# The last expert pair of a mixture-of-experts block added by TensorE, the read-back queued behind the last weights, and small head loads moved

**Profile.** One profiled execution on the slowest core, in us unless ns is written; L12 is line 12 of the kernel. 1 busy time (PEld: TensorE's weight loads), 2 busy tenths in 40 slices (PEclk: granted clock), 3 DMA queues, 4 the chain that ended last, 5 costly groups with the idle time before them and its releaser, 6 DMA issues.

```text
span 1658.9 us, 18167 instructions
## 1 busy us (share of the span) xinstructions
PE 1402.1 (85%) x7823; PEld 809.9 (49%) x7823; DVE 507.2 (31%) x858; ACT 171.7 (10%) x314; POOL 312.0 (19%) x261
## 2 busy tenths in 40 slices
PE   7999999999999995899887887887787787787781
PEld 7887544455655443455444444444444444444440
DVE  2789993445542124311111111111111111111113
ACT  3003213211110000000000000000000000000001
POOL 2587203433330000011010010010010000000001
PEclk9999999999999997899999999999999999999996
DMA  6211221111113634799999999999999999999963
GB/s 213 84 69 52 74 78 51 51 51 52 51 51 134 236 133 184 287 425 422 425 425 425 424 424 424 426 425 426 425 424 425 426 425 427 424 426 424 427 270 156
DMA packets 67999, 464.40 MB, mean 280 GB/s; under 512 B 15013, under 2 KB 23513, under 8 KB 43343
## 3 DMA queue, kind: packets, MB, share of 16 engines
q1 hardware_dynamic: 57216, 452.55, 66.1%
q0 software_dynamic: 10304, 10.53, 1.8%
q10 hardware_dynamic: 399, 0.16, 0.0%
HBM read 467.37 MB, written 20.97 MB: 294 GB/s over the span
## 4 chain that ended last, share of the span: by engine, by line
DMA 46%; PE 46%; DVE 3%; POOL 3%; issue 1%; ACT 1%; ACTq 0%; SPq 0%; POOLq 0%; DVEq 0%
DMA arena<-w_ed 23%; DMA arena<-w_eg 14%; PE PS L586 14%; DMA arena<-w_eu 8%; PE PS L773 7%; PE PS L526 6%; PE PS L788 4%; PE PS L603 3%; PE PS L715 3%; POOL arena L1087 2%; PE PS L646 2%; PE PS L500 1%; PE PS L766 0%; DMA arena<-hn_rows,idx_pair 0%; PE PS L673 0%
## 5 line engine op out<-in xcount | busy, mean ns | idle before, releaser
L773 PE MATMUL PS<-arena 128*64 128x256 f32 x4096 | 497.2, 394 | 101.6 <-DMA arena<-w_eg 81.5
L773 PEld LDWEIGHTS PS<-arena 128*64 128x64 f32 x4096 | 302.3, 136 | 298.7 <-issue 133.3
L788 PE MATMUL PS<-arena 128*64 128x512 f32 x1024 | 234.9, 600 | 66.6 <-DMA arena<-w_ed 66.6
L586 PE MATMUL PS<-arena 128*128 128x512 f32 x576 | 255.3, 600 | 0.7 <-ACT arena L905 0.7
L1627 DVE COPY arena<-PS 128x256 f32<-128x256 f32 x64 | 27.2, 425 | 558.9 <-PE PS L782 558.9
L1161 POOL DMA_INDIRECT y_rows<-arena,to_rows x64 | 63.9, 998 | 707.7 <-ACT arena L1018 699.3
L788 PEld LDWEIGHTS PS<-arena 128*64 128x64 f32 x1024 | 79.9, 137 | 193.7 <-issue 191.0
L586 PEld LDWEIGHTS PS<-arena 128*128 128x128 f32 x576 | 109.6, 193 | 132.4 <-issue 130.3
L1284 DVE SCALAR_TENSOR_TENSOR arena<-arena 128x512 f32<-128x512 f32 x240 | 169.0, 784 | 0.0
L526 PE MATMUL PS<-arena 128*128 128x264 f32 x608 | 136.0, 387 | 1.4 <-ACTq L921 1.4
L526 PEld LDWEIGHTS PS<-arena 128*128 128x128 f32 x608 | 115.5, 190 | 21.7 <-ACTq L921 1.8
(11 more groups left out here) (206 smaller groups left out, 855.4 us busy)
## 6 DMA issues: line engine op xcount, KB each, us to landing
arena<-w_eg SPq DMA_DIRECT2D x64, 2048.0 KB, 47.5
arena<-w_eu SPq DMA_DIRECT2D x64, 2048.0 KB, 46.9
arena<-w_ed SPq DMA_DIRECT2D x64, 2048.0 KB, 47.1
arena<-w_in SPq DMA_DIRECT2D x10, 2048.0 KB, 7.8
arena<-w_in SPq DMA_DIRECT2D x8, 1024.0 KB, 12.1
arena<-w_pw SPq DMA_DIRECT2D x2, 2048.0 KB, 8.5
arena<-w_out SPq DMA_DIRECT2D x2, 2048.0 KB, 17.3
arena<-y_rows SPq DMA_DIRECT2D x8, 512.0 KB, 7.2
```

Source lines behind the costliest of these rows:

```text
L586: t = pe.matmul(PS[:, b, :], w[:, k, P * c:P * c + P], moving[:, k, 0:T], start=(k == 0), stop=(k == KT - 1))
L773: t = pe.matmul(PS[CAP * g:CAP * g + CAP, bank, 256 * a:256 * a + 256], xv[:, k, col0:col0 + CAP], w[:, k, g], start=(k == 0), stop=(k == ...
L788: t = pe.matmul(PS[CAP * g:CAP * g + CAP, 6 + e, :], hT[e][:, j % 2, j // 2, :], w[:, j, 512 * g:512 * g + 512], start=(j == 0), stop=(j = ...
```

**Old kernel.**

| what | us |
|---|---|
| median of 3 runs | 1665.55 |
| lowest and highest | 1661.64, 1666.45 |
| the profiled execution | 1660.69 |
| its span in the trace | 1658.9 |
| first matmul of the first projection | 20.76 |
| first gate matmul of the experts | 673.68 |
| last down product of expert 63, start | 1619.51 |
| read-back of y, first issue | 1627.01 |
| last norm on VectorE, start (1.28 us long) | 1650.46 |
| TensorE busy, share of the span | 85% |

**Computes.**

```python
def reference(x, ...):
    h = concat([meta, x])                       # 528 x 1024
    hn = rmsnorm(h, norm1_g)
    proj = hn @ w_in                            # q, k, v, gates, convolution inputs
    ...                                         # gated linear attention and causal convolution
    h = h + (g_a * branch_a + g_b * branch_b) @ w_out
    y = hier_moe(rmsnorm(h, norm2_g), ...)      # w_gate, w_up: 64 x 1024 x 512; w_down: 64 x 512 x 1024
    h = h + y
    return rmsnorm(h, final_norm_g)[:, 16:, :]

def hier_moe(xt, ...):
    # top-1 group of 8, then top-2 of its 8 experts; weights = g_w * top_p
    # expert e, for the tokens that chose it:
    #     y = (silu(x @ w_gate[e]) * (x @ w_up[e])) @ w_down[e]
    return einsum('tk,tkd->td', weights, y_slot)
```

**Change tried.** Results of the last two experts (62 and 63) are no longer scattered. Two matrices, `spread[0]` and `spread[1]`, hold for each of their slots the routing weight in the column of its token; TensorE multiplies them with the evicted results, and adds the second expert's rows of `y_rows` through a diagonal of the routing weights (`diag_w`), in the same PSUM banks. VectorE adds the first expert's rows and then the PSUM sum. Since rows of tokens that chose the last pair are no longer written, `y_rows` is cleared early in the kernel (eight stores of 512 KB). The read-back is issued once experts 0 to 61 are stored and 185 matrices are used, in the queue behind the last loads, with the final norm's vector among it. The buffers at the end move to other slots. At the head, ScalarE issues only the load of the first norm's vector; the eight other small loads go to SyncE's queue behind the first chunk, and their turn on TensorE goes behind the first projection pair. Semaphores of the three norms are shared. In `slots_by_row(3, ...)` a two-column product finds the routing weight of each slot of the last pair.

```diff
...
         ysb = [view(MID + D + 512 * i, 512) for i in range(2)]
-        fgb = wslot[3][:, 0:D]
-        yt = [view(HNT + 8192 + D * i, D) for i in range(4)] + [view(RING + D * i, D) for i in range(4)]
-        fin = [view(RING + 4096 + D * i, D) for i in range(NT)]
+        C_SLOT, Y_SLOTS, F_SLOT, OVER_SLOTS = 182 % NSLOTS, (183 % NSLOTS, 184 % NSLOTS), 185 % NSLOTS, (190 % NSLOTS, 191 % NSLOTS, 189 % NSLOTS)
+        spread = [wslot[C_SLOT][:, 512 * e:512 * e + 512] for e in range(2)]
+        diag_w = wslot[C_SLOT][:, 1024:1536].rearrange("p (i t) -> p i t", i=NT)
+        token_no = wslot[C_SLOT][:, 1536:2048]
+        fgb = wslot[C_SLOT][:, 2048:3072]
+        yt = [wslot[Y_SLOTS[i // 4]][:, D * (i % 4):D * (i % 4) + D] for i in range(8)]
+        fin = [wslot[F_SLOT][:, D * i:D * i + D] for i in range(NT)]
+        y_over = wslot[188 % NSLOTS][:, 0:512]
+        last_wgt = view(PRM + 264, 16, "p (c e) -> p c e", c=2 * NT)
+        last_tok = view(PRM + 280, 2)
+        last_w = view(PRM + 282, 2)
...
             sp.dma_start(ring[0][:, :, ga:gb], gates).then_inc(sem("chunk_loaded0"), 16)
+            cwr = conv_w.rearrange("t (c p) -> (t c) p", p=P)
+            for dst, src in ((prow[:, 0, :], cwr[0:P]), (prow[0:120, 1, :], cwr[P:248]), (prow[R_GLA:R_GLA + 8, 2, :], gla_norm_g),
+                             (prow[R_CB:R_CB + 8, 2, :], conv_b), (prow[R_LG:R_LG + 8, 2, :], conv_ln_g),
+                             (prow[R_LB:R_LB + 8, 2, :], conv_ln_b), (prow[R_BG:R_BG + 16, 2, :], b_gate),
+                             (prow[R_BD:R_BD + 4, 2, :], b_decay)):
+                sp.dma_start(dst, src).then_inc(sem("prow_loaded"), 16)
             chunk(1)
...
                 chunk(n)
+                if n == 6:
+                    y_clear = y_d.rearrange("(a p g) c -> a p (g c)", p=P, g=2)
+                    sp.wait_ge(sem("const_ready"), 5)
+                    for a in range(8):
+                        sp.dma_start(y_clear[a], view(QE, D)).then_inc(sem("y_cleared"), 16)
                 if n == C_PW + 1:
...
                 sp.nop()
-            sp.wait_ge(sem("weights_used"), 3 * NE - 8)
-            sp.dma_start(fgb, final_g.partition_broadcast(P)).then_inc(sem("fg_loaded"), 16)
-            sp.wait_ge(sem("weights_used"), 3 * NE)
-            sp.wait_ge(sem("y_stored0"), 16 * NE // 2)
-            sp.wait_ge(sem("y_stored1"), 16 * NE // 2)
+            sp.wait_ge(sem("weights_used"), 185)
+            sp.wait_ge(sem("y_stored0"), 16 * (NE // 2 - 1))
+            sp.wait_ge(sem("y_stored1"), 16 * (NE // 2 - 1))
             y_of = y_d.rearrange("(k i p g) c -> k i p (g c)", k=2, i=NT, g=2)
...
                     sp.dma_start(yt[2 * i + k], y_of[k, i]).then_inc(sem(f"y_back{i}"), 16)
+                if i == 0:
+                    sp.dma_start(fgb, final_g.partition_broadcast(P)).then_inc(sem("fg_loaded"), 16)
             for i in range(NT):
...
                     pe.wait_ge(sem("prm_ready"), 1)
-                    pe.wait_ge(sem("xT_taken"), 2)
+                    pe.wait_ge(sem("xT_taken"), 3)
                 for k in range(KT):
...
                 t.then_inc(sem("xT_done"), 1)
-            turn_x(0)
-            pe.wait_ge(sem("prow_loaded"), 16 * 9)
-            for a, (r0, n) in enumerate(((0, P), (P, 120), (PB, R_END))):
-                t = pe.transpose(PS[:, 7, r0:r0 + n], prow[0:n, a, :], ident[0:n, 0:n])
-            t.then_inc(sem("prm_turned"), 1)
-            for pos in range(1, NT + 1):
+            pe.wait_ge(sem("const_ready"), 1)
+            pe.wait_ge(sem("norm1_loaded"), 16)
+            pe.transpose(PS[:, 7, PB:PB + 8], prow[R_N1:R_N1 + 8, 2, :], ident[0:8, 0:8]).then_inc(sem("prm_turned"), 1)
+            for pos in range(NT + 1):
                 turn_x(pos)
...
             t.then_inc(sem("pair_done"), 1)
+            pe.wait_ge(sem("prow_loaded"), 16 * 8)
+            for a, (r0, n) in enumerate(((0, P), (P, 120), (PB, R_END))):
+                t = pe.transpose(PS[:, 7, r0:r0 + n], prow[0:n, a, :], ident[0:n, 0:n])
+            t.then_inc(sem("prm_turned"), 1)
             for n in range(4):
...
                         proj528(w, slice(P * c, P * c + P))
+                    if c:
+                        pe.wait_ge(sem("prm_taken"), 1)
                     proj528(w, slice(256 + P * c, 256 + P * c + P))
...
             slots_by_row(1, OR, AB, NE).then_inc(sem("idx_done"), 1)
+            pe.wait_ge(sem("last_wgt_ready"), 1)
+            slots_by_row(3, OR, last_wgt.rearrange("p c e -> p (c e)"), 2).then_inc(sem("last_w_done"), 1)
             def turn_rows(rows):
...
                     pe.wait_ge(sem(f"h_ready{e}"), n // 2)
+                if n == 1:
+                    pe.wait_ge(sem("last_w_taken"), 1)
                 w = slot_ready(pe, "g", n)
...
                 pe.nop()
+            pe.wait_ge(sem("combine_ready"), 1)
+            pe.wait_ge(sem("y_taken0"), NE // 2)
+            pe.wait_ge(sem("y_taken1"), NE // 2)
+            for i in range(NT):
+                for e in range(2):
+                    for g in range(2):
+                        pe.matmul(PS[:, 2 * i + g, :], spread[e][CAP * g:CAP * g + CAP, P * i:P * i + P], ysb[e][CAP * g:CAP * g + CAP, :],
+                                  start=(e == 0), stop=False)
+                pe.wait_ge(sem(f"y_back{i}"), 32)
+                for g in range(2):
+                    t = pe.matmul(PS[:, 2 * i + g, :], diag_w[:, i, :], yt[2 * i + 1][:, 512 * g:512 * g + 512], start=False, stop=True)
+                t.then_inc(sem("combined"), 1)
         @block.scalar
...
             link = linker(act, "act_order")
-            cwr = conv_w.rearrange("t (c p) -> (t c) p", p=P)
-            for dst, src in ((prow[:, 0, :], cwr[0:P]), (prow[0:120, 1, :], cwr[P:248]),
-                             (prow[R_N1:R_N1 + 8, 2, :], norm1_g), (prow[R_GLA:R_GLA + 8, 2, :], gla_norm_g),
-                             (prow[R_CB:R_CB + 8, 2, :], conv_b), (prow[R_LG:R_LG + 8, 2, :], conv_ln_g),
-                             (prow[R_LB:R_LB + 8, 2, :], conv_ln_b), (prow[R_BG:R_BG + 16, 2, :], b_gate),
-                             (prow[R_BD:R_BD + 4, 2, :], b_decay)):
-                act.dma_start(dst, src).then_inc(sem("prow_loaded"), 16)
+            act.dma_start(prow[R_N1:R_N1 + 8, 2, :], norm1_g).then_inc(sem("norm1_loaded"), 16)
             for i in ORDER1:
...
                             act.wait_ge(sem("acc_done"), a_tasks.index(("o", c - 2)) + 1)
+                        act.wait_ge(sem("y_cleared"), 128)
                         act.activation(elast[c], Bf[:, :, P * c + P - 1:P * c + P], ACT.Exp, scale=-1.0 / TAU)
...
             pool.wait_ge(sem("to_rows_ready"), 1)
+            pool.wait_ge(sem("y_cleared"), 128)
             for i in range(NPAIR):
...
                     gather(i + 2)
-                scatter(2 * i)
-                scatter(2 * i + 1)
+                if i + 1 < NPAIR:
+                    scatter(2 * i)
+                    scatter(2 * i + 1)
+            pool.wait_ge(sem("weights_used"), 183)
+            pool.iota(token_no, pattern=[[1, T]], base=0, channel_multiplier=0, allow_small_or_imprecise_dtypes=True).then_inc(sem("token_no_ready"), 1)
             pool.wait_ge(sem("over_ready"), 1)
...
                 pool.wait_ge(sem("weights_used"), 3 * NE)
-                pool.wait_ge(sem("y_stored0"), 16 * NE // 2)
...
                 m.then_inc(sem("xT_taken"), 1)
-            dve.wait_ge(sem("const_ready"), 1)
+            dve.wait_ge(sem("prm_turned"), 1)
+            dve.tensor_copy(prm[:, PB:PB + 8], PS[:, 7, PB:PB + 8]).then_inc(sem("prm_ready"), 1)
+            dve.wait_ge(sem("prm_ready"), 1)
             mean_square(0)
...
             scales(1)
-            dve.wait_ge(sem("prm_turned"), 1)
-            link(dve.tensor_copy(prm[:, 0:PB + R_END], PS[:, 7, 0:PB + R_END]))
-            dve.nop().then_inc(sem("prm_ready"), 1)
             mean_square(3)
...
             mean_square(4)
-            take_x(2)
             take_x(1)
             scales(4)
+            take_x(2)
             take_x(3)
             take_x(4)
+            dve.wait_ge(sem("prm_turned"), 2)
+            dve.tensor_copy(prm[:, 0:PB], PS[:, 7, 0:PB])
+            link(dve.tensor_copy(prm[:, PB + 8:PB + R_END], PS[:, 7, PB + 8:PB + R_END]))
+            dve.nop().then_inc(sem("prm_taken"), 1)
             link(dve.tensor_scalar(prm[:, 0:PB], prm[:, 0:PB], 0.5, None, ALU.mult))
...
             tt(wgt[1], wgt[0], m4[3], ALU.mult)
+            tt(last_wgt, A8[:, :, NE - 2:NE], each(view(PRM, 8), 2), ALU.mult)
+            dve.nop().then_inc(sem("last_wgt_ready"), 1)
             def indices(bank, n):
...
             dve.nop().then_inc(sem("to_rows_ready"), 1)
+            link(dve.tensor_copy(last_tok, tok[:, NE - 2:NE]))
+            dve.wait_ge(sem("last_w_done"), 1)
+            dve.tensor_copy(last_w, PS[:, 3, 0:2]).then_inc(sem("last_w_taken"), 1)
             def overflow_places():
...
```

(91 more changed lines are left out.)

**Forecast.** The prediction took the experts' stage as bound by the weight stream, with a serial tail behind it. Tail 7.5 us, head 1 us and clears and two-column product 0 gave 8.5 us off 1665.55: 1657 us, range 1651.5 to 1661.5.

**Outcome.** Change in run time: -0.61%.

The changed kernel took 1654.29 us (median of 4 runs) beside 1666.0 us for the kernel before in the same rounds: a ratio of 0.9939, interval 0.9922 to 0.9957. The profiled execution took 1654.16 us, its span 1652.4 us.

A forecast was written before the change was run, and what follows sets the result against it.

The forecast's parts named there:

- The main cause: Behind the last weight: last pair's scatter off the path, y read back as the weight stream runs dry; 7.5 us less.
- The predicted term: Tail behind the last weight: last norm ends at about 1644 us instead of 1651.7, put at 7.5 us less.
- the DMA engine that is done last: Tail read-back: this engine still moves its sixteenth of 4.5 MB, about 12 us; last tile pair lands at about 1631 us.
- TensorE's sums: Tail: six products of 0.44 us per row tile, the first done at about 1626.5 us, ahead of VectorE.
- The adds on VectorE: Tail: a 1.30 us add becomes one of about 1.23 from PSUM; rounds no cheaper, first two adds run while data arrive.
- The issue of the read-back: Tail: the read-back's issue waits for the store of expert 61, at about 1607 us, still ahead of 1619.
- The head: Kernel start: ScalarE no longer issues nine small loads ahead of its table load, transposes are moved; counted as 1 us less.
- The way to the slower side: Clearing y holds up the w_in chunk, starving TensorE some 12 us: about 1669 us; slower overall was given 0.05.

**Why the prediction was right, and what it mis-sized.**

**The main cause holds.** The prediction put the gain behind the last weight: the scatter of the last pair off the path, and the read-back of y running while the weight stream runs dry. That is where it was made. The stretch from the start of expert 63's down product to the end of the last norm fell from 32.2 to 25.1 us, in the changed kernel, in its repetition and in the kernel with the tail of the change alone, which by itself took 6.4 us off (ratio 0.9962, interval 0.9943 to 0.9981). With the read-back issued after the last matrix instead, the stretch was 30.4 us: so 5.3 of the 7.1 us are the early read-back, and 1.8 us the scatter left out with the sums on TensorE. The predicted term was 7.5 us, the total 8.5. The measured totals are ratios of 0.9939, some 10 us, and, over more runs, 0.9952 (0.9937 to 0.9967), 8.0 us. The 7.1 us of the stretch lie inside the second interval; what the rest is worth, if it isn't noise, stays open.

Before the change the rate falls in steps from 369 GB/s at 1590 us to 48 just before the last weight lands, and the mean busy share of the 16 DMA engines with it, from 0.8 to 0.1 (0.13 from 1616 to 1619 us). After the change the y tiles lift the rate to between 225 and 419 GB/s from 1614 to 1627 us, at a mean busy share of 0.99. The prediction took 396 GB/s for 1590 us, which is the rate of 1585 to 1587. Its reckoning that the DMA engine that is done last ends some 12 us behind the last weight, at about 1631 us, came out: the rate reaches zero at 1631.5. That each engine has an equal share of these bytes was an estimate; the views give only the mean of the 16.

**The first step that was mis-sized: TensorE's sums.** For each row tile TensorE adds the last pair's results by four products over 64 rows and the second expert's rows by two diagonal products over 128. The prediction took six products of 0.44 us, from 255.3 us over 576 records, so 2.7 us a tile, and held TensorE ahead of VectorE. But a float32 product of 512 columns leaves two records in these traces: 32 for the 16 products over 64 rows, 16 for the eight over 128. In the trace the two diagonal products of a tile are 4 records in 1.91 us, 0.96 us each; the four products over 64 rows are 8 records in 1.92 us, 0.48 us each. A tile takes 3.83 us. The first sum was done at 1628.6 us, not 1626.5, and TensorE, not VectorE, closes the chain. With the diagonal products left out, the stretch was 23.0 us, with TensorE off the chain: the mis-sized term cost 2.1 us. It stayed small because VectorE, with its waits for the mean square and rsqrt (0.65 to 0.69 us of waiting for GpSimd before each norm), was only that far from setting the end itself; it was free again at 1638.81 + 1.28 = 1640.09 us, when TensorE finished at 1640.13. The last norm ended at 1645.4 us against the 1644 that was predicted.

That this is so near is in part luck. The prediction chained VectorE's work to a stretch of 32.2 - 7.5 = 24.7 us, and once TensorE was off the chain it took 23.0. So VectorE's chain was put 1.7 us too long, and that hid most of the 2.1 us which TensorE was put too short.

The 64-row products cost half, 0.48 us beside 0.96, because their records overlap more: one record of a 64-row product lasts as long as one of a 128-row product (median 589 and 592 ns), yet eight of them fit into 1.92 us where four of the others take 1.91. What lets them overlap isn't shown.

**The adds on VectorE.** The prediction said that a round of VectorE (its adds and the norm of one row tile) gets no cheaper and that the gain is in when the first adds run. The second half holds. The first doesn't quite: from one norm to the next it was 4.8 and 4.8 us before, and 4.3 and 3.3 us after, as the two adds, one of them now from PSUM (1.22 us against 1.30), take 2.33 us up to VectorE's next operation instead of 2.75, and the last of these rounds has one add less left. With the second expert's rows added by VectorE again, 5.2 us more work for it, the stretch was 26.6 us. Taking these adds off VectorE is therefore worth 3.6 us (26.6 to 23.0) where TensorE's products are left out too, and 1.5 us (26.6 to 25.1) where TensorE has to do them.

**The issue of the read-back** was put at 1607 us, by the 2.28 us of the last scatter before, and came at 1613.49. That scatter ran when the weights were all in. The store of expert 61 runs under the weight stream and took 7.9 us (issued 1605.49), as it had before the change, where the median of all 64 was 8.1 us. The first pair of tiles was in at 1622.8 us all the same, near the predicted 1622. An earlier issue wasn't tried.

**The head, taken as 1 us.** The six traces with the new head start the second projection group between 25.96 and 27.39 us, mean 26.57; the two with the old one at 27.88 and 27.16, mean 27.52. That is 0.95 us, though the two groups overlap. In the first pair of traces it had turned into 0.6 us of delay by 575 us, through the clock near 300 us. At the start of expert 63's down product the traces with the new head are ahead by 0.1 us (three against one, 1619.40 against 1619.51), and among the longer executions by 0.9 us (three against one, 1648.01 against 1648.93), with single traces up to 1.9 us apart. In times it can't be seen: the kernel with the head alone ran 0.3 us under the kernel before, by means of three and seven runs. That it lasts is neither shown nor excluded.

**The way to the slower side** was that clearing y (4 MB written) holds up a weight chunk and starves TensorE for some 12 us. It didn't happen: from 100 to 150 us TensorE was busy for 47.7 us before and after, and from 150 to 200 us for 47.9 and 48.1, while the DMA rate from 100 to 150 us rose from 85 to 148 GB/s.

**What to carry to other kernels.**

A read-back or any fixed work behind a long DMA stream belongs in the queue behind the last load, as soon as what it depends on is done: here the rate fell from 369 to 48 GB/s over the last 30 us of the weight stream, that room had stood unused, and the early read-back in it was worth 5.3 us. If the last stage's own result would hold that up, take it out of the round trip through DRAM and add it from where it lies. Before pricing matmuls by busy time over count, count how many records one product of that type leaves (two here, for float32 and 512 columns). And before moving work from one engine to another, price the chain that is left without it: here the two engines were 2 us apart.

**What the runs showed of the hardware that was not expected.**

One GpSimd operation, 528 elements a partition, took 34.7 us in some executions and 1.6 in others, by the same code. VectorE runs 60 operations of 512 elements back to back there. The timeline of VectorE and GpSimd in the kernel before, where GpSimd's L1093 gets through in 1.60 us, and where an operation of the same form in an earlier batch (L1087) takes 36.08 us:

```profile
102.17 39.83 DVE L1284 SCALAR_TENSOR_TENSOR arena<-arena 128x512 f32<-128x512 f32 x60
...
107.09 36.08 POOL L1087 TENSOR_TENSOR arena<-arena 128x528 f32<-128x528 f32 x1 [4.76 <-ACT arena L899]
...
147.56 49.49 DVE L1284 SCALAR_TENSOR_TENSOR arena<-arena 128x512 f32<-128x512 f32 x60
...
155.89 1.60 POOL L1093 TENSOR_TENSOR arena<-arena 128x528 f32<-128x528 f32 x1 [4.12 <-ACT arena L924]
161.07 1.45 POOL L1093 TENSOR_TENSOR arena<-arena 128x528 f32<-128x528 f32 x1 [3.58 <-ACT arena L924]
```

and with the tail of the change alone, where it is held for 34.71 us, until 1.2 us behind the end of VectorE's 60 operations:

```profile
146.83 41.88 DVE L1317 SCALAR_TENSOR_TENSOR arena<-arena 128x512 f32<-128x512 f32 x60
...
155.15 34.71 POOL L1123 TENSOR_TENSOR arena<-arena 128x528 f32<-128x528 f32 x1 [4.12 <-ACT arena L953]
```

VectorE's 60 operations take 7.6 us less (41.88 against 49.49), but ScalarE waits 29.7 us for GpSimd, and TensorE 21.5 us for ScalarE; TensorE stands idle from 170 to 191 us, and its granted clock is 0.50 from 175 us. The four traces of executions above 1680 us all have the held operation, the four below 1661 us don't, and the longer runs are 25 to 29 us above the others of the same kernel. The operation starts 8.3 us after VectorE's first in both, so the profile doesn't show what decides. The change isn't needed for it: the kernel before has runs of both lengths (no long one of it was traced), and with the head alone changed the trace has the held operation too. In the batch before, at 102 us, the operation was held in short executions as well: 36.08 us in the kernel before, until 1.2 us behind the end of VectorE's 60 (143.17 against 142.00 us), as with the tail alone at 155 us (189.86 against 188.71). What it waits for in that time no trace names.
